# An expert loop with streamed weights, written out, with the gather of the next pair and the addition of the last pair placed between up and down

## The chip, the cores and the metric

The kernel is one program on one core of a Trainium2 chip. The metric is the device time of one execution in microseconds (us). The engines of the core run beside each other, each in its own program order, and meet at semaphores: TensorE (PE; its weight loads are PEld), VectorE (DVE), ScalarE (ACT), GpSimd (POOL) and SyncE (SP), which here does little else than issue DMAs.

## The reference, cut to what matters

The model is a first block and then two layers of a second block. Each of those two layers ends in a mixture of experts, in which every expert chooses its own tokens:

```python
def ec_moe(h, w_router, w_gate, w_up, w_down):
    cap = EC_CAPACITY * n_tok // N_EXPERTS
    aff = softmax(einsum('bnd,de->bne', h, w_router), axis=-1)
    g, idx = lax.top_k(swapaxes(aff, 1, 2), cap)           # each expert takes `cap` tokens
    xs = h[idx]                                            # gather
    hid = silu(xs @ w_gate) * (xs @ w_up)
    ye = (hid @ w_down) * g
    return zeros(n_tok, d).at[idx].add(ye)                 # scatter-add
```

There are 16 experts, the model width and the hidden width are both 1024, and everything is float32. The first layer runs this over 512 latent tokens (64 per expert) and, with the same weights, over 256 context tokens (32 per expert). The second layer runs it over the latent tokens alone. `h` is a normalised row times `1 + scale` plus `shift`; the kernel applies these two after the gather.

## The kernel before, in words

Both expert layers are made by `experts` (L2231), once with the context (`C = 1`, the first expert layer) and once without (`C = 0`, the second). The 16 experts are taken as 8 pairs. The two experts of a pair lie side by side in TensorE's columns (64 each), and the context's tokens, 32 per expert, are multiplied by the same weights in a second run of matmuls.

**Weights.** A pair has 24 chunks of 1 MB: 8 for gate, 8 for up, 8 for down. They go through a ring of 8 slots in SBUF. A matrix is multiplied in two halves (`kh` in `matrix`, L2321), and each half waits for its four chunks, uses them and frees their four slots together at its end by the semaphore `used`. SP (L2289) waits for that and then issues the four loads that refill these slots. So there are two groups of four slots that take turns, and a load can be at most two halves ahead of its use. I call the halves of a pair g0, g1, u0, u1, d0, d1.

**The other work of TensorE in a pair.** The gather (`gather`, L2301) multiplies the token rows by a 0/1 choice matrix and gives the chosen tokens turned, into the PSUM banks 6 and 7. The scatter (`scatter`, L2346) multiplies the transposed gate matrix by the experts' output, one bank at a time, 8 products for the latent tokens and 4 for the context, and DVE adds each to the token's sum (`add`, L2459) before its bank can be used again. There are also transposes of the gates and of the hidden activations.

**The order.** PE, DVE, ACT and SP each run a hardware loop over the pairs (`Fori`). In iteration `pr` PE does: gate, scatter of the pair before, up, gather of the pair after, transposes of gates and hidden, down. The first iteration scatters zeros, and the last one gathers a pair that doesn't exist, so there are 9 gathers and 9 scatters per layer for 8 pairs. DVE does: choice and gate matrices, the additions, `silu(gate) * up` (L2480), then scale and shift of the gathered tokens (`tokens_out`, L2444) in three parts of two operations. ACT does the silu and copies PSUM to SBUF.

Of the kernel before, what the change touches and what calls it, by code (L numbers as in the profile page):

```python
# [7 lines left out]
F32 = mybir.dt.float32  # L8
ALU = mybir.AluOpType
# [56 lines left out]
def constants():  # L66
# [20 lines left out]
    parts["iota"] = np.broadcast_to(np.arange(CAP_L), (P, CAP_L))  # L87
    parts["band"] = np.concatenate([np.where(p[None, :] >= p[:, None], 0, -NEG), np.zeros((P, P + CTX)),
# [23 lines left out]
    second = ["iota", "band"]  # L112
# [590 lines left out]
def first_block(k):  # L703
    nc = k.nc
    stream, c1 = k.stream, k.c1
    with ExitStack() as ctx:
# [9 lines left out]
        k.stream.limit = k.moe_at[0] + RING  # L716
# [964 lines left out]
def norm_tiles(k, nt, x, residual=None, to_next=None, store=None):  # L1681
# [12 lines left out]
    with ExitStack() as ctx:  # L1694
# [9 lines left out]
        with nc.Block() as block:  # L1704
# [94 lines left out]

            @block.sync  # L1800
# [7 lines left out]
    normed.close(nt)  # L1808
    if products_:
        ready.close(2 * nt)  # L1810
        taken.close(2 * nt)
# [51 lines left out]
def layer(k, l, x, mod, a, b):  # L1863
# [7 lines left out]
    with ExitStack() as outer:  # L1871
# [33 lines left out]
        with ExitStack() as inner:  # L1905
            rows = gate_rows(k, k.alloc(inner), l, 0, mod, nw)

            norm_tiles(k, ntq, x, residual=(project_out(k, mixT, z, ntq),) + rows, to_next=(u, mixT, mod, 3))
    with ExitStack() as inner:
        moe = by_token(a)  # L1910
        experts(k, k.alloc(inner), l, x, mod, ntq, moe, u, mixT)
# [314 lines left out]
def expert_chunk(dram, l, pair, j):  # L2226

    return dram["w_exp"][l, pair, j]


def experts(k, sb, l, x, mod, ntq, moe, u, uT):  # L2231

    nc, c, c2 = k.nc, k.c, k.c2
    with_ctx = ntq > NTL
    aff = sb("aff", [P, NT2, N_EXP])
    pos = sb("pos", [P, NT2, N_EXP + 2])
    xsL = sb("xsL", [P, KD, 2, CAP_L])
    xsC = sb("xsC", [P, KD, 2, CAP_C])
    choL = sb("choL", [P, NTL, 2, CAP_L])
    choC = sb("choC", [P, 2, 2, CAP_C])  # L2240
    gatL = sb("gatL", [P, NTL, 2, CAP_L])
    gatC = sb("gatC", [P, 2, 2, 2, 2, CAP_C])
    gtL = sb("gtL", [P, NTL, P])
    gtC = sb("gtC", [P, 2, 2, P])
    hidL = sb("hidL", [P, FF])
    hidC = sb("hidC", [P, BANK])
    htL = sb("htL", [P, KD, P])
    htC = sb("htC", [P, KD // 2, P])
    yeL = sb("yeL", [P, D])
    yeC = sb("yeC", [P, BANK])  # L2250
    with ExitStack() as ctx:
        route(k, k.alloc(ctx), uT, aff, pos, ntq, [moe] + [b[tuple([slice(None)] * len(b.shape))]
                                                           for b in (gatC, yeL, yeC, gtL, gtC)])
    sg = k.sig
    used, choice, gath, xs_, gatd, gtr, gts = (sg[n] for n in ("used", "choice", "gath", "xs", "gatd", "gtr", "gts"))
    silu, hid, htr, hts, yes, scat, added = (sg[n] for n in ("silu", "hid", "htr", "hts", "yes", "scat", "added"))
    inner_v, inner_s = sg["inner_v"], sg["inner_s"]
    base = k.moe_at[l]
    stream = k.stream
    assert stream.taken == base and 24 % RING == 0 and RING == 8  # L2260
    PAIRS = N_EXP // 2
    PER = PAIR_CHUNKS
    C = int(with_ctx)
    NG = 2 + C
    n_sc = 2 * NTL + 4 * C
    GB, UB, CG, CU, MISC = 0, 2, 4, 5, 6

    def slot(j):
        return stream.slot(base + j).rearrange("p (k c) -> p k c", k=4)

    with nc.Block() as block:
        @block.vector
        def _(dve):

            for s in (yes, gtr, htr):
                dve.sem_inc(s.sem, 1)

        @block.sync
        def _(sp):
            stream.issue(sp)  # L2280
            assert stream.issued == base + RING
    for s in (yes, gtr, htr):
        s.close(1)

    with nc.Block() as block:
        @block.sync
        def _(sp):
            def fetch(pr, j, freed):
                sp.wait_ge(used.sem, used.of(freed))  # L2289
                sp.dma_start(slot(j), expert_chunk(k.dram, l, pr, j)).then_inc(stream.landed(base + j)[0], 16)  # L2290
# [5 lines left out]
            for j in range(RING, PER):  # L2296
                fetch(PAIRS - 1, j, 6 * (PAIRS - 1) + j // 4 - 1)

        @block.tensor
        def _(pe):  # L2300
            def gather(n):  # L2301

                pe.wait_ge(choice.sem, choice.of(n))
                for part in range(2):
                    for c_ in range(4):
                        for t in range(NTL):
                            ch = 4 * part + c_
                            mm = pe.matmul(k.ps[:, MISC + part, c_ * P:(c_ + 1) * P], u[:, t, ch * P:(ch + 1) * P],
                                           choL[:, t, :, :].rearrange("p a s -> p (a s)"), start=t == 0,
                                           stop=t == NTL - 1, skip_group_check=True)  # L2310
                    mm.then_inc(gath.sem, 1)
                if C:
                    pe.wait_ge(xs_.sem, xs_.of(NG * (n - 1) + 1))
                    for ch in range(KD):
                        for t in range(2):
                            mm = pe.matmul(k.ps[:, MISC, ch * HD:(ch + 1) * HD], u[:, NTL + t, ch * P:(ch + 1) * P],
                                           choC[:, t, :, :].rearrange("p a s -> p (a s)"), start=t == 0, stop=t == 1,
                                           skip_group_check=True)
                    mm.then_inc(gath.sem, 1)

            def matrix(pr, m, bank, cbank, lhsL, lhsC):  # L2321


                for kh in range(2):
                    for x in range(4):
                        j = 8 * m + 4 * kh + x
                        sem, first = stream.landed(base + j)
                        pe.wait_ge(sem, first + 16 * (PER // RING) * pr)
                    w = [[slot(8 * m + 4 * kh + 2 * half + par) for par in range(2)] for half in range(2)]
                    for kk in range(4):  # L2330
                        for half in range(2):
                            for par in range(2):
                                mm = pe.matmul(k.ps[HD * par:HD * par + HD, bank + half, :], lhsL(4 * kh + kk, par),  # L2333
                                               w[half][par][:, kk, :], start=kh + kk == 0, stop=kh == 1 and kk == 3,
                                               skip_group_check=True)
                    if C:
                        for kk in range(4):
                            for par in range(2):
                                for half in range(2):
                                    q = 32 * (2 * par + half)  # L2340
# [451 lines left out]
```

## Time and profile before

| | us |
|---|---|
| median of 3 runs | 3646.22 |
| lowest and highest of them | 3645.26, 3650.37 |
| the profiled execution's own time | 3648.26 |
| its span, first to last instruction | 3646.5 |
| of it, first expert layer, first gate to last down | 744.8 |
| of it, second expert layer, first gate to last down | 553.9 |

The profiled execution is 2.0 us above the median and its span 1.8 us below its own time; the sums of the prediction are differences and are added to the one or the other. PE is busy for 84% of the span, but that is a mean over stages with different limits, and the two expert layers differ: in the first the DMA engines are busy for 64% of the time, in the second for 85%.

### The profile page before, as it was taken

The page shows a single profiled execution, that of the slowest core. Times are in us where ns is not written, and L with a number is a line of the kernel's source. Part 1 is how long each engine was busy: PE and PEld are TensorE (multiplying, and loading weights), DVE is VectorE, ACT ScalarE, POOL GpSimd, SP SyncE. Part 2 cuts the span into 40 slices and gives each one's busy share as a digit, 9 for nine tenths or more (in the row PEclk, how much of TensorE's full clock was granted, in tenths as well). Part 3 has the DMA queues.
Part 4 walks back from the last instruction along what each step waited for, and adds up shares of the span by engine and source line. Part 5 has one row for each costly group of instructions (what it writes and reads, how often), then busy time and mean ns, then how long its engine had stood idle before and what let it go on. Part 6 is the DMA issues. An engine that isn't in the chain of part 4 may idle for free. (4 is left out here: it accounts for less than half of the span.)

```text
span 3646.5 us, 40876 instructions
## 1 busy us (share of the span) xinstructions
PE 3076.7 (84%) x16584; PEld 1802.4 (49%) x16584; DVE 1279.1 (35%) x2637; ACT 545.2 (15%) x1052; POOL 16.3 (0%) x16
## 2 busy tenths in 40 slices
PE   7377778969999969999599999999489987898885
PEld 6245566538885446674443333333167743333332
DVE  1655323422321038476521111111653743111114
ACT  1200012421110031352100000000112610000000
POOL 0000000000000000000000000000000000000000
PEclk9677589889999979999699999999789988999997
DMA  3020231012222221260146666666221014888883
GB/s 124 12 117 34 82 138 47 30 46 73 77 70 87 81 59 55 96 209 12 46 185 276 276 276 276 276 276 276 104 76 47 5 55 191 362 367 364 348 365 154
DMA packets 92398, 551.63 MB, mean 151 GB/s; under 512 B 24272, under 2 KB 24784, under 8 KB 27248
## 3 DMA queue, kind: packets, MB, share of 16 engines
q1 hardware_dynamic: 92272, 549.89, 39.0%
q8 instruction: 87, 1.43, 0.2%
q14 instruction: 39, 0.32, 0.0%
HBM read 547.76 MB, written 2.10 MB: 151 GB/s over the span
## 5 line engine op out<-in xcount | busy, mean ns | idle before, releaser
L2333 PE MATMUL ps<-ring,xsL 128*64 128x512 f32 x2048 | 473.2, 617 | 65.0 <-DMA ring<-in_w_exp 61.2
L2333 PEld LDWEIGHTS ps<-ring,xsL 128*64 128x64 f32 x2048 | 146.3, 142 | 388.1 <-issue 297.2
L1587 PE MATMUL ps<-hT,ring 128*128 128x264 f32 x1408 | 313.5, 386 | 2.5 <-PEq L272 2.5
L1587 PEld LDWEIGHTS ps<-hT,ring 128*128 128x128 f32 x1408 | 267.4, 190 | 48.4 <-issue 2.7
L2333 PE MATMUL ps<-ring,htL 128*64 128x512 f32 x1024 | 225.0, 594 | 19.3 <-ACT htC L2505 9.9
L2463 DVE TENSOR_TENSOR tokens_a<-tokens_a,ps 128x512 f32<-128x512 f32 x108 | 74.2, 687 | 388.4 <-PE ps L2357 388.4
L286 PE MATMUL ps<-hT,ring 128*128 128x264 f32 x640 | 145.8, 391 | 24.0 <-DMA ring<-in_w 20.1
L1552 PE MATMUL ps<-ring,actT 128*128 128x512 f32 x352 | 154.2, 601 | 7.0 <-PEq L1575 7.0
L2463 DVE TENSOR_TENSOR tokens_b<-tokens_b,ps 128x512 f32<-128x512 f32 x72 | 49.5, 687 | 310.3 <-PE ps L2357 310.3
L2333 PEld LDWEIGHTS ps<-ring,htL 128*64 128x64 f32 x1024 | 73.2, 137 | 160.4 <-issue 160.4
L286 PEld LDWEIGHTS ps<-hT,ring 128*128 128x128 f32 x640 | 123.2, 193 | 46.8 <-DMA ring<-in_w 20.8
L1982 PE MATMUL ps<-tokens_a,ring 128*128 128x384 f32 x416 | 137.8, 494 | 3.7 <-PEq L367 3.7
L2357 PE MATMUL ps<-yeL,gtL 128*128 128x512 f32 x288 | 138.6, 619 | 2.7 <-ACT yeC L2509 1.6
L2341 PE MATMUL ps<-ring,xsC 128*32 128x512 f32 x1024 | 116.5, 595 | 0.0
L2480 DVE TENSOR_TENSOR hidL<-hidL,ps 128x1024 f32<-128x1024 f32 x16 | 19.5, 1221 | 274.8 <-PE ps L2341 164.2
L1552 PEld LDWEIGHTS ps<-ring,actT 128*128 128x128 f32 x352 | 67.9, 193 | 92.9 <-issue 92.9
L1982 PEld LDWEIGHTS ps<-tokens_a,ring 128*128 128x128 f32 x416 | 80.2, 193 | 60.2 <-issue 7.5
L1982 PE MATMUL ps<-tokens_b,ring 128*128 128x256 f32 (+1 forms) x416 | 103.4, 411 | 3.3 <-PEq L1704 3.3
L2100 DVE SCALAR_TENSOR_TENSOR z<-pad,cols,z 128x783 f32<-128x783 f32 (+1 forms) x120 | 101.9, 890 | 2.1
L1632 DVE TENSOR_SCALAR conv<-raw,cols 128x512 f32<-128x512 f32 x44 | 19.4, 484 | 219.3 <-ACTq L192 219.3
L601 ACT COPY probT<-ps 128x1280 f32<-128x1280 f32 (+5 forms) x80 | 81.1, 1014 | 98.7 <-PE ps L492 98.3
L2497 ACT COPY gtL<-ps 128x512 f32<-128x512 f32 x16 | 9.4, 586 | 561.9 <-PE ps L2373 561.9
(483 smaller groups left out, 4020.9 us busy)
## 6 DMA issues: line engine op xcount, KB each, us to landing
ring<-in_w_exp SPq DMA_DIRECT2D x384, 1024.0 KB, 8.7
ring<-in_w SPq DMA_DIRECT2D x73, 1024.0 KB, 4.9
ring<-in_w_mod SPq DMA_DIRECT2D x48, 1024.0 KB, 5.0
h<-in_x SPq DMA_DIRECT2D x2, 2048.0 KB, 8.0
gb<-in_rows SPq DMA_DIRECT2D x8, 512.0 KB, 4.3
out_dram<-h SPq DMA_DIRECT2D x4, 512.0 KB, 2.6
near<-in_bias SPq DMA_DIRECT2D x8, 240.0 KB, 5.2
tables<-in_const SPq DMA_DIRECT2D x2, 672.0 KB, 6.3
```

The costliest lines, as they stand in the source:

```text
L286: mm = pe.matmul(out, lhsT, rhs, start=start, stop=stop, skip_group_check=True)
L601: act.copy(probT[0:u["turn"], i % 2, 0:2 * nt, 0:u["n"]], T[0:u["turn"], 0:2 * nt, 0:u["n"]]).then_inc(pt_ready.sem, 1)
L1552: mm = pe.matmul(k.ps[:, 2 * j + half, :], actT[:, f, P * j:P * j + P], s[:, kk, half * BANK:(half + 1) * BANK], start=f == 0, stop=f == F ...
L1587: mm = pe.matmul(k.ps[:, 4 * (j % 2) + 2 * gv + h, 0:HALF1], w(c_), hT[:, c_, h * HALF1:(h + 1) * HALF1], start=c_ == 0, stop=c_ == KD - 1 ...
L1632: steps.free(dve.tensor_scalar(y, x, cw, None, ALU.mult))
L1982: mm = pe.matmul(ps[:, bank + h, 0:half], w(c_), uT[:, c_, h * half:(h + 1) * half], start=c_ == 0, stop=c_ == KD - 1, skip_group_check=True)
L2100: steps.free(dve.scalar_tensor_tensor(z[:, g, :], src, w, z[:, g, :], ALU.mult, ALU.add))
L2333: mm = pe.matmul(k.ps[HD * par:HD * par + HD, bank + half, :], lhsL(4 * kh + kk, par), w[half][par][:, kk, :], start=kh + kk == 0, stop=kh ...
L2341: mm = pe.matmul(k.ps[q:q + CAP_C, cbank, :], lhsC(4 * kh + kk, par), w[half][par][:, kk, :], start=kh + kk == 0, stop=kh == 1 and kk == 3 ...
L2357: pe.matmul(k.ps[:, MISC + i % 2, :], lhsT, rhs, start=True, stop=True, skip_group_check=True).then_inc(scat.sem, 1)
L2463: dve.tensor_tensor(y, y, k.ps[:, MISC + i % 2, :], ALU.add).then_inc(added.sem, 1)
L2480: dve.tensor_tensor(h[:, :], h[:, :], src, ALU.mult).then_inc(hid.sem, 1)
```

## The change

The loops are written out: each engine's instructions stand in the program once for each of the 8 pairs, and the loads are issued by the same routine as all the other weights (`stream.issue`, on SP). There are now 8 gathers and 8 scatters per layer. Inside a pair PE's order is: gate, up, transposes of gates and hidden, gather of the next pair, scatter of the pair before, down. The gather writes the banks of up (2, 3 and 5), and its scale and shift move from DVE to ACT, 8 operations for the latent tokens and 8 for the context, each with the scale and shift of a channel as scalars ("turned activations"). The gate matrix of the context is kept as one array with its two halves side by side, so that a context product of the scatter uses 64 rows instead of 128 of which 64 are zero; the number of products stays 4. The transposed gates have two buffers. The zeroing of buffers and one block of barriers ahead of the loop are gone. Code behind `if G` (a gather by row DMA) isn't built, since `G = 0`.

```diff
@@ experts: the order on PE, DVE and ACT @@
-            gather(1)
-            with pe.Fori(0, PAIRS) as pr:
-                pe.wait_ge(xs_.sem, xs_.of(NG * pr + NG))
-                matrix(pr, 0, GB, CG, ...)
-                pe.wait_ge(yes.sem, yes.of((1 + C) * pr))
-                scatter(pr)
-                matrix(pr, 1, UB, CU, ...)
-                pe.wait_ge(added.sem, added.of(n_sc * pr + n_sc))
-                gather(pr + 2)
...
+                gather(0)
+            for n in range(PAIRS):
+                pe.wait_ge(xs_.sem, xs_.of(PARTS * (n + 1)))
+                matrix(n, 0, GB, CG, *xs)
+                pe.wait_ge(yes.sem, yes.of(PARTS * n))
+                matrix(n, 1, UB, CU, *xs)
+                turn_gates(n)
+                turn_hidden(n)
+                if n + 1 < PAIRS:
...
+                        gather(n + 1)
+                pe.wait_ge(gts.sem, gts.of(n + 1))
...
+                if n >= 1:
+                    scatter(n - 1)
+                pe.wait_ge(hts.sem, hts.of(PARTS * (n + 1)))
+                if n + 1 < PAIRS:
+                    pe.wait_ge(xs_.sem, xs_.of(PARTS * (n + 2)))
+                matrix(n, 2, UB, CU, ...)
+            pe.wait_ge(yes.sem, yes.of(PARTS * PAIRS))
+            scatter(PAIRS - 1)
...
-                    tick(dve.tensor_tensor(dst, src, sc, ALU.mult))
-                    settle(ticks)
-                    tick(dve.tensor_tensor(dst, dst, sh, ALU.add))
...
+            for n in range(PAIRS):
+                if n + LEAD < PAIRS:
+                    choose(n + LEAD)
+                gate(n)
+                for part in range(PARTS):
...
+                    dve.tensor_tensor(h[:, :], h[:, :], src, ALU.mult).then_inc(hid.sem, 1)
...
+                if n >= 1:
+                    add(n - 1)
...
+            def modulate(n):
+                for part in range(PARTS):
+                    act.wait_ge(xs_turned.sem, xs_turned.of(PARTS * n + part + 1))
+                    for ch in range(KD):
...
+                        steps.free(act.activation(dst[:, ch, :, :]..., psf[:, at:at + m], ACT.Identity,
+                                                  scale=mod[:, 4 * KD + ch, ...], bias=mod[:, 3 * KD + ch, ...]))
+                    steps.tell(xs_.sem)
...
+                if n + 1 < PAIRS:
+                    modulate(n + 1)
+                act.wait_ge(used.sem, used.of(6 * n + 6))
+                act.copy(yeL[:, :], ...).then_inc(yes.sem, 1)
@@ the loads on SP @@
-            with sp.Fori(0, PAIRS - 1) as pr:
-                for j in range(RING, PER):
-                    fetch(pr, j, 6 * pr + j // 4 - 1)
-                for j in range(RING):
-                    fetch(pr + 1, j, 6 * pr + 5 + j // 4)
...
+            stream.issue(sp)
```

PE, one pair of the second expert layer, from the first half of up on, before. `xsL` holds the gathered tokens, `choL` the choice matrix, `gatL` the gates, `hidL` the hidden activations; the matmuls are counted as the kernel writes them (the trace has two for each), and the register rows belong to the loop.

```order
L2333 MATMUL ps<-ring,xsL 64x512 x16
L2367 REGISTER_ALU
L2303 REGISTER_ALU
L2308 MATMUL ps<-choL,tokens_a 128x128 x32
L2370 REGISTER_ALU
L2371 ISA
L2373 MATMUL ps<-const,gatL 128x128 x4
L2385 REGISTER_ALU
L2389 MATMUL ps<-const,hidL 128x128 x8
```

The same engine and place in the changed kernel, a whole pair from gate to down; `yeL` and `gtL` are the scatter's operands.

```order
L2333 MATMUL ps<-ring,xsL 64x512 x64
L2355 MATMUL ps<-const,gatL 128x128 x4
L2368 MATMUL ps<-const,hidL 128x128 x8
L2311 MATMUL ps<-choL,tokens_a 128x128 x32
L2384 MATMUL ps<-yeL,gtL 128x512 x8
L2333 MATMUL ps<-ring,htL 64x512 x32
```

Gate and up now stand in one run of 64 matmuls, and everything that uses no weights from the ring stands in one run before down.

DVE, the second expert layer, from the last addition of a pair to the first scaled tokens, before; `tokens_b` is the sum over the experts.

```order
L2463 TENSOR_TENSOR tokens_b<-tokens_b,ps 128x512
L2477 ISA
L2478 REGISTER_ALU
L2480 TENSOR_TENSOR hidL<-hidL,ps 128x1024
L2447 ISA
L2453 TENSOR_TENSOR xsL<-ps,mod 128x512
L2408 REGISTER_ALU
L2455 TENSOR_TENSOR xsL<-xsL,mod 128x512
```

The same engine in the changed kernel, one pair.

```order
L2428 TENSOR_TENSOR choL<-const_83,pos 128x512
L2428 TENSOR_TENSOR gatL<-const_83,pos 128x512
L2433 TENSOR_TENSOR gatL<-gatL,aff 128x512
L2488 TENSOR_TENSOR hidL<-hidL,ps 128x1024
L2473 TENSOR_TENSOR tokens_b<-tokens_b,ps 128x512 x8
```

The additions moved behind the product with up, and the two operations on `xsL` left DVE; ACT has them in the changed kernel.

## Rows read from the trace of the kernel before

**Rows 1.** Stretches, one for each expert layer: length, busy times, clock, DMA share, GB/s.

```profile
1831.30:2576.10 744.80, 712.17 (x4192) 285.07 (x4192) 138.37 (x224) 54.25 (x70) 0.00 (x0) 0.99 0.64 259
3040.90:3594.80 553.90, 484.33 (x2272) 199.38 (x2272) 92.36 (x128) 38.34 (x39) 0.00 (x0) 0.96 0.85 348
```

**Rows 2.** PE's timeline, first expert layer: start, length, line [idle before, releaser].

```profile
1925.69 7.09 PE L2333 MATMUL ps<-ring,xsL 128*64 128x512 f32 x32 [1.91 <-DMA ring<-in_w_exp]
...
1936.31 7.09 PE L2333 MATMUL ps<-ring,xsL 128*64 128x512 f32 x32
...
1946.90 7.70 PE L2357 MATMUL ps<-yeL,gtL 128*128 128x512 f32 x16
...
1958.34 7.09 PE L2333 MATMUL ps<-ring,xsL 128*64 128x512 f32 x32
...
1979.52 7.41 PE L2308 MATMUL ps<-choL,tokens_b 128*128 128x128 f32 x64
...
1990.29 0.61 PE L2373 MATMUL ps<-const,gatL 128*128 128x128 f32 x4
...
1992.51 1.04 PE L2389 MATMUL ps<-const,hidL 128*128 128x128 f32 x8
...
1995.21 7.09 PE L2333 MATMUL ps<-ring,htL 128*64 128x512 f32 x32 [1.23 <-ACT htC L2505]
...
2018.34 7.09 PE L2333 MATMUL ps<-ring,xsL 128*64 128x512 f32 x32 [1.88 <-DMA ring<-in_w_exp]
```

**Rows 3.** PE's timeline, one pair of the second expert layer.

```profile
3180.13 8.80 PE L2333 MATMUL ps<-ring,xsL 128*64 128x512 f32 x32 [5.67 <-DMA ring<-in_w_exp]
3190.06 7.09 PE L2333 MATMUL ps<-ring,xsL 128*64 128x512 f32 x32 [1.13 <-DMA ring<-in_w_exp]
3197.08 7.70 PE L2357 MATMUL ps<-yeL,gtL 128*128 128x512 f32 x16
3204.71 14.13 PE L2333 MATMUL ps<-ring,xsL 128*64 128x512 f32 x64
3218.77 7.41 PE L2308 MATMUL ps<-choL,tokens_a 128*128 128x128 f32 x64
3227.75 0.66 PE L2373 MATMUL ps<-const,gatL 128*128 128x128 f32 x4 [1.57 <-DVEq L2457]
3228.24 1.04 PE L2389 MATMUL ps<-const,hidL 128*128 128x128 f32 x8
3230.45 13.95 PE L2333 MATMUL ps<-ring,htL 128*64 128x512 f32 x64 [1.18 <-ACT htL L2502]
3249.98 9.71 PE L2333 MATMUL ps<-ring,xsL 128*64 128x512 f32 x32 [5.58 <-DMA ring<-in_w_exp]
```

**Rows 4.** Stretches behind PE waits of 1.96, 5.67, 2.84; clock is third from right.

```profile
2109.10:2119.10 10.00, 8.06 (x30) 0.83 0.95 397
3174.50:3187.50 13.00, 7.37 (x28) 2.31 (x30) 0.00 (x0) 1.01 (x1) 0.00 (x0) 0.74 1.01 425
2917.00:2925.00 8.00, 5.16 (x9) 1.99 (x8) 1.38 (x2) 1.28 (x1) 0.00 (x0) 0.79 0.28 99
```

**Rows 5.** Code loads: 1831 to 1925, then 1925 to 2485 (no code row at all).

```profile
q8 instruction: 4, 0.07, 0.3%
...
q1 hardware_dynamic: 20757, 151.09, 67.0%
```

**Rows 6.** Third load of a group, issued 3190.1 and 3070.6; queue between 3077 and 3079.

```profile
ring<-in_w_exp SPq DMA_DIRECT2D x1, 1024.0 KB, 8.8
...
ring<-in_w_exp SPq DMA_DIRECT2D x1, 1024.0 KB, 10.1
...
q8 instruction: 1, 0.02, 3.0%
```

**Rows 7.** Groups of instructions: count, busy us, mean ns of one.

```profile
L2480 DVE TENSOR_TENSOR hidL<-hidL,ps 128x1024 f32<-128x1024 f32 x16 | 19.5, 1221 | 274.8 <-PE ps L2341 164.2
...
L1794 ACT ACTIVATE tokens_a<-ps,mod 128x128 f32<-128x128 f32 x96 | 34.7, 466 | 0.7 <-PE ps L1720 0.7
```

More of the change, by code:

```diff
@@ L1798, in _ @@
                         steps.tell(moved.sem)
+            if keep is not None:
+                @block.gpsimd
+                def _(pool):
+                    for t in range(nt):
+                        pool.wait_ge(normed.sem, normed.of(t + 1))
+                        pool.dma_start(keep[P * t:P * t + P, :], u[:, t, :]).then_inc(sg["kept"].sem, 16)
             @block.sync
@@ L1808, in norm_tiles @@
     normed.close(nt)
+    if keep is not None:
+        sg["kept"].close(16 * nt)
     if products_:
@@ L2256, in experts @@
+    xs_turned, xs_, gatd, gtr, gts = (sg[n] for n in ("xs_turned", "xs", "gatd", "gtr", "gts"))
     silu, hid, htr, hts, yes, scat, added = (sg[n] for n in ("silu", "hid", "htr", "hts", "yes", "scat", "added"))
[L2257 to L2266, printed above, removed]
@@ L2268, in slot @@
-    def slot(j):
-        return stream.slot(base + j).rearrange("p (k c) -> p k c", k=4)
-    with nc.Block() as block:
[L2272 to L2290, printed above, removed]
-            with sp.Fori(0, PAIRS - 1) as pr:
-                for j in range(RING, PER):
-                    fetch(pr, j, 6 * pr + j // 4 - 1)
-                for j in range(RING):
-                    fetch(pr + 1, j, 6 * pr + 5 + j // 4)
-            for j in range(RING, PER):
-                fetch(PAIRS - 1, j, 6 * (PAIRS - 1) + j // 4 - 1)
+    chunks = [[stream.take() for _ in range(PAIR_CHUNKS)] for _ in range(PAIRS)]
@@ L2318, in gather, with matrix @@
                                            skip_group_check=True)
-                    mm.then_inc(gath.sem, 1)
-            def matrix(pr, m, bank, cbank, lhsL, lhsC):
+                    mm.then_inc(xs_turned.sem, 1)
+            def matrix(n, m, bank, cbank, lhsL, lhsC):
                 for kh in range(2):
[L2325 to L2329, printed above, removed]
+                    first = 8 * m + 4 * kh
+                    for j in range(first, first + 4):
+                        stream.wait(pe, chunks[n][j])
+                    w = [[slot(n, first + 2 * half + par) for par in range(2)] for half in range(2)]
@@ L2394, in _, with scatter @@
-            pe.wait_ge(yes.sem, yes.of((1 + C) * PAIRS))
-            pe.wait_ge(gts.sem, gts.of((1 + C) * PAIRS))
-            scatter(PAIRS)
+            def scatter(n):
+                for i in range(N_SC):
+                    if n >= 1 or i >= 2:
+                        pe.wait_ge(added.sem, added.of(N_SC * n + i - 1))
+                    if i == 1 and G:
+                        pe.wait_ge(indexed.sem, indexed.of(min(n + LEAD + 2, PAIRS)))
+                    t, half = i // 2, i % 2
+                    if t < NTL:
+                        lhsT, rhs = gtL[:, n % 2, t, :], yeL[:, half * BANK:(half + 1) * BANK]
+                    else:
+                        b = slice(HD * half, HD * half + HD)
+                        lhsT, rhs = gtC[b, n % 2, t - NTL, :], yeC[b, :]
+                    pe.matmul(ps[:, MISC + half, :], lhsT, rhs, start=True, stop=True,
+                              skip_group_check=True).then_inc(scat.sem, 1)
@@ L2522, in experts @@
-    stream.taken = stream.issued = base + PER * PAIRS
-    for j in range(PER - RING, PER):
-        stream.freed(base + PER * (PAIRS - 1) + j, used.sem, used.base - 5 + j // 4)
-    stream.limit = k.moe_at[l + 1] + RING if l + 1 < LAYERS else len(stream.chunks)
-def route(k, sb, uT, aff, pos, ntq, zeros):
+                    act.wait_ge(htr.sem, htr.of(PARTS * n + 2))
+                    act.copy(htC[:, :, :], ps[:, CG, :].rearrange("p (k s) -> p k s", k=4)).then_inc(hts.sem, 1)
+                if n + 1 < PAIRS:
+                    modulate(n + 1)
@@ L2531, in route, with _ @@
+        @block.sync
+        def _(sp):
+            stream.issue(sp)
+    used.close(6 * PAIRS)
+    for s in (choice, gatd, gtr, gts):
+        s.close(PAIRS)
+    for s in (xs_turned, xs_, silu, hid, htr, hts, yes):
+        s.close(PARTS * PAIRS)
+    if G:
+        listed.close(PAIRS)
+        indexed.close(PAIRS)
+        fetched.close(32 * PAIRS)
+    scat.close(N_SC * PAIRS)
+    added.close(N_SC * PAIRS)
+def route(k, sb, uT, aff, pos, ntq, moe):
     nc, c, c2 = k.nc, k.c, k.c2
```

353 lines of the change are left out of this document (183 added, 170 removed).

## The prediction

> **What bounds the kernel now.** I read the two expert layers first by stretches [rows 1]: in the first TensorE is busy for 712 of 744.8 us while the DMA engines are at 0.64, in the second TensorE is busy for 484 of 553.9 us and the DMA engines are at 0.85. So the first is bound by TensorE's program order, and the second by weights and order together. Then I read TensorE's timeline for one pair of each layer [rows 2, 3]; the reader is to see there how long each piece takes and which waits end with a DMA.
>
> From these rows come all terms. A half matrix takes 1936.31 - 1925.69 = 10.6 us in the first layer (with the context) and 3197.08 - 3190.06 = 7.0 us in the second. The scatter takes 1958.34 - 1946.90 = 11.4 and 7.6 us, the gather 1990.29 - 1979.52 = 10.8 and, up to its last row, 7.3 us (7.41 with an overlap of about 0.1 like its neighbours'). From the end of the gather to down there are 4.9 us of transposes and waits in the first layer (1995.21 - 1990.29) and 4.4 in the second. **The refill** of a group of four slots has two prices. With an idle queue it lands 12.5 us after its slots were freed: d0 ends at 1995.21 + 10.6 = 2005.8 and g0 of the next pair, which uses the same slots, starts at 2018.34; in the second layer d0 ends at 3230.45 + 7.0 = 3237.5 and g0 starts at 3249.98. With a busy queue it lands 9.9 us after the group before it (g0 at 3180.13, g1 at 3190.06). The 1.9 us of wait at each pair's edge in the first layer are therefore the refill (12.5 - 10.6) and not the loop.
>
> The Trainium skill, in "Runtime: NRT & Kernel Launch", section "Instruction fetch mechanics", says that a taken branch out of the code at hand stalls the engine, and that this is a reason to write loops out. The trace gives it no room: the refill already explains all of the 1.9 us, so by the rows the gain from the missing branch is 0. By the rule it could be at most 14 x 1.9 = 26.6 us.
>
> **The change, part by part.**
>
> *One gather and one scatter less per layer, and a shorter way from up to down.* After up TensorE now turns gates and hidden at once. It waits for DVE's product of 1.22 us [rows 7] plus about 0.2 of signalling, and 12 transposes take 2.7 - 1.23 = 1.5 us [rows 2] (8 of them 0.9): 2.8 us in the first layer and 2.3 in the second, in place of 4.9 and 4.4. The waits for `htC` and for the scale and shift go under gather and scatter.
>
> *Scale and shift on ACT.* 34.7 us for 96 operations of the same form is 0.36 us each [rows 7], so 8 take 2.9 us and the context's 8 narrower ones at most as much. They lie beside the scatter (7.6 and 11.4 us) and cost nothing, except where no scatter stands: in the first pair of each layer TensorE waits some 2.8 to 3.2 us, and at the layer's start 1 us more than now.
>
> *DVE.* The additions, the scatter's pace, are the same instructions; I cost their move at nothing, since the hidden product no longer stands behind them and nothing on DVE is queued for TensorE at that point.
>
> *All work without weights in one place.* This is the term that the diff hides. d0, d1, g0, g1, u0, u1 now follow each other without a pause, and the ring holds only two groups. First layer: g0 waits 1.9 us as now, g1 is just in time (its slots were freed one half plus 1.9 us = 12.5 us earlier), u0 waits 1.9 us again, u1 not. Sum: 48 halves x 10.61 = 509.3; waits 15 x 1.9 = 28.5 (the first pair has one); the stretch between up and down 2.8 + 10.8 + 2.8 in the first pair, 25.0 in six, 14.2 in the last = 180.6. Together 718.4, with 3.4 for the clock after the two waits of 2.8 us 721.8, against 744.8; with start and a dropped block of barriers (+0.9 - 0.5) **-22.6 us**. Per full pair this is 92.5 against 92.65 now: the whole gain is the surplus gather and scatter.
>
> Second layer: here the refill is slower than a half. From the end of d0: 12.5 until g0 lands, then 9.9 for each of g1, u0, u1, then 7.0 for u1, 17.2 between up and down (2.3 + 7.3 + 7.6), 7.0 for d0: 73.5 us, against 69.85 in the pair of [rows 3]. Now, the scatter between gate and up (7.6 us) hides a refill; afterwards it stands where both groups are already full.
>
> *The clock.* Behind the wait of 5.67 us the granted clock falls to its lower level, 1.2 GHz, for a while (mean 0.74 over 13 us [rows 4]; so it is behind all 7 such waits), and g0 takes 8.80 or 9.71 us instead of 7.0 [rows 3]. Now this is free, since g1's weights come 9.9 us after g0's whatever g0 does. Afterwards u0's refill starts at g0's end: 7.0 + 1.8 to 2.7 + 12.5 against 2 x 9.9, that is 1.5 to 2.3 us later; I take 2.0, so 75.5 us per pair. A wait of 2.84 us lowered the clock too (0.79), and waits of about 1.9 us did in 2 of 7 pairs of the first layer (0.83), at about 1.7 us each. Sum of the layer: 36.5 for g0 to u1 of the first pair (4 x 7.0 + 5.5 and 2.9 of waits), 12.8, d0 7.0, six times 75.5, once 68.2 (no gather), d1 7.0 = 584.5 against 553.9, with the start (+1.3 - 0.5) **+31.4 us**.
>
> *Code.* In the loops no code was loaded: 4 code loads while the first pair ran and none in the 560 us behind it [rows 5]. The first layer has 2 x 4192 / 8 = 1048 PE and PEld instructions per pair [rows 1], so one code load per 262. A code load inside a run of weights delays what stands behind it: the third load of a group landed 10.1 us after its issue instead of 8.8 with one code load in the queue, 1.3 us [rows 6]. Written out, the four halves d1, g0, g1, u0, during which the refills are awaited, hold 512 such instructions in the first layer and 256 in the second: 2 and 1 code loads per pair. That is 0 to 2 x 1.3 x 7 = 18 us and 0 to 9 us; not every one falls into a run, so I take two thirds and a little less, 12 and 5, **+17 us**. Longer waits in the first layer can also lower its clock more often, 0 to 10 us; I take 0.
>
> The same section of the Trainium skill has code prefetched in blocks while the one before runs, at a cost that is "mostly hidden". By that rule this term is 0; by the row it is 1.3 us wherever the queue is the bound. For TensorE's own stream the trace agrees (no wait there ends with a code load); for the weights it does not.
>
> Sum: -22.6 + 31.4 + 17 = +25.8. Against the profiled execution (3648.3) that is 3674, against the median, 2.0 lower, 3672.
>
> **The rivals.**
> 1. *Code loads cost nothing*, because they fall where the queue is idle (0.64 busy in the first layer speaks for it, 0.85 in the second and the 1.3 us of [rows 6] against it): -22.6 + 31.4 = +8.8, and if loads issued without the loop's registers land up to 0.2 us earlier in each of the 22 refills of the layers that set a pair's length, +5 to +9: 3651 to 3655. This is also the outcome by the rule on code above.
> 2. *Faster.* TensorE keeps its higher clock through waits of 2.9 us, and code costs nothing: then the second layer is 584.5 - 7 x 2.0 = 570.5, +17.4, and the first loses its 3.4: -22.6 - 3.4 + 17.4 = -8.6: 3638. It decides from the point where g0's half stays at 7.0 us behind its wait. All 7 waits of the trace speak against it.
> 3. *Everything at its upper end*: code 27 in place of 17 and the clock 10 in the first layer: +45.8: 3692.
> 4. *The gather hides nothing because ACT is late*: modulation beyond the scatter would show as a wait ahead of down; 2.9 us against 7.6 leave it no room, and I give it nothing.
>
> **How the numbers follow.** The forecast has 0.52, rival 1 0.25, rival 2 0.07, rival 3 0.16. The time is that of the forecast, 3672. The range leaves out rival 2 and the lower part of rival 1, and goes up to rival 3: 3648 to 3692. A measurement of this kernel tells about 0.2% (7.3 us) from no change. Faster by more is rival 2: 0.07. Within it lies over half of rival 1 and a little of the forecast's lower end: 0.17. Slower: 0.76.
>
> **What would show it.** In the second expert layer of the changed kernel g0, g1, u0 and u1 should each wait for a DMA (about 5.3, then 1 to 3, 3 to 5, and 1 to 3 us), a pair should take 74 to 77 us, and the layer from first gate to last down about 584 to 592; the first about 720 to 735, with waits at g0 and u0 of 1.9 or 3.2 us. Code loads should appear in both. I am wrong if a pair of the second layer takes under 72 us, or if the first layer's pairs lie above 95 or below 90 us.

## The result, and the profile after

The changed kernel takes 3688.07 us (median of 4 runs, 3682.92 to 3690.33) against 3646.45 (before, with a fourth run beside the three of its table): a ratio of 1.0113, 95% interval 1.0100 to 1.0126, so 1.1% slower. Its profiled execution is the lowest of the four, 3682.92 us with a span of 3680.9, that is 34.7 us above the profiled one of before; the medians lie 41.6 us apart.

Stretches of both expert layers of the changed kernel, with the columns of [rows 1]:

```profile
1827.24:2572.83 745.59, 695.80 (x4056) 280.58 (x4056) 93.15 (x157) 80.43 (x175) 0.00 (x0) 0.98 0.66 265
3038.49:3629.12 590.63, 485.83 (x2192) 204.22 (x2192) 61.54 (x84) 49.68 (x88) 0.00 (x0) 0.93 0.80 327
```

The first layer takes as long as before (745.6 against 744.8), although its PE is busy 16.4 us less: the dropped gather and scatter have become waits. The second is 36.7 us longer; it has fewer matmul records (2192 against 2272) but as much busy time, since many of them run slower (below), and its DMA share fell from 0.85 to 0.80.

PE's timeline, one pair of the first layer (answers to [rows 2]):

```profile
2012.09 7.09 PE L2333 MATMUL ps<-ring,xsL 128*64 128x512 f32 x32 [1.80 <-DMA ring<-in_w_exp]
...
2024.20 7.09 PE L2333 MATMUL ps<-ring,xsL 128*64 128x512 f32 x32 [1.45 <-DMA ring<-in_w_exp]
...
2035.12 7.09 PE L2333 MATMUL ps<-ring,xsL 128*64 128x512 f32 x32 [0.26 <-DMA ring<-in_w_exp]
...
2048.70 7.09 PE L2333 MATMUL ps<-ring,xsL 128*64 128x512 f32 x32 [2.92 <-DMA ring<-in_w_exp]
...
2059.29 0.66 PE L2355 MATMUL ps<-const,gatL 128*128 128x128 f32 x4
...
2084.13 7.09 PE L2333 MATMUL ps<-ring,htL 128*64 128x512 f32 x32
```

All four halves of gate and up now wait for weights, 6.4 us in this pair, where only g0 waited before, 1.9 us. From the end of up to down it is 24.8 us (predicted 25.0).

PE's timeline, one pair of the second layer (answers to [rows 3]):

```profile
3108.76 8.88 PE L2333 MATMUL ps<-ring,xsL 128*64 128x512 f32 x32 [5.48 <-DMA ring<-in_w_exp]
3118.70 7.09 PE L2333 MATMUL ps<-ring,xsL 128*64 128x512 f32 x32 [1.05 <-DMA ring<-in_w_exp]
3131.59 9.41 PE L2333 MATMUL ps<-ring,xsL 128*64 128x512 f32 x32 [5.81 <-DMA ring<-in_w_exp]
3141.53 7.09 PE L2333 MATMUL ps<-ring,xsL 128*64 128x512 f32 x32 [0.53 <-DMA ring<-in_w_exp]
3148.54 0.65 PE L2355 MATMUL ps<-const,gatL 128*128 128x128 f32 x4
...
3165.53 13.95 PE L2333 MATMUL ps<-ring,htL 128*64 128x512 f32 x64
3185.18 5.39 PE L2333 MATMUL ps<-ring,xsL 128*64 128x512 f32 x12 [5.69 <-DMA ring<-in_w_exp]
```

Here g0 and u0 each wait over 5 us, and each is stretched behind its wait (8.88 and 9.41 instead of 7.09 us). Pairs 1 to 6 (the first is pair 0; g0 of pair 7 starts at 3565.17) take (3565.17 - 3108.76) / 6 = 76.1 us.

The same over pairs 1 to 6 of either layer, as groups (count, busy us, mean ns of one, idle us before):

```profile
L2333 PE MATMUL ps<-ring,xsL 128*64 128x512 f32 x768 | 178.3, 618 | 35.1 <-DMA ring<-in_w_exp 35.1
...
L2333 PE MATMUL ps<-ring,xsL 128*64 128x512 f32 x768 | 195.4, 667 | 75.7 <-DMA ring<-in_w_exp 75.7
```

Undisturbed, these 768 products take 170.1 us (the fifth and sixth experiments have them so), so the slower halves cost 8.2 us in the first layer's six pairs and 25.3 us in the second's.

Code loads of the changed kernel (packets, MB, share): pairs 1 to 6 of the first layer, then of the second. Behind them the third load of two groups, issued at 2023.6 and at 2035.8, with its us to landing, and the queue while the second of these was under way (2042.3 to 2046):

```profile
q8 instruction: 25, 0.41, 0.3%
...
q8 instruction: 14, 0.23, 0.2%
...
ring<-in_w_exp SPq DMA_DIRECT2D x1, 1024.0 KB, 8.9
...
ring<-in_w_exp SPq DMA_DIRECT2D x1, 1024.0 KB, 10.3
...
q8 instruction: 1, 0.02, 1.7%
```

25 loads in 575 us where [rows 5] had none in 560. The group with one of them on its way took 10.3 - 8.9 = 1.4 us longer to its third load; it is the group that u1 waited 2.92 us for. This is one pair of groups; all of them are compared below, behind the experiments that take the code away.

### The profile page after: what moved, and what is told of

Same layout as the page of the kernel before. It is cut to its first block and busy times, and to the rows that moved or that the text cites. A ratio compares the mean times of both kernels' runs of the same rounds, so it can differ in the third digit from the quotient of the medians.

```text
span 3680.9 us, 38800 instructions
## 1 busy us (share of the span) xinstructions
PE 3057.0 (83%) x16368; PEld 1799.6 (49%) x16368; DVE 1200.7 (33%) x2522; ACT 590.9 (16%) x1230; POOL 10.6 (0%) x6
## 5 line engine op out<-in xcount | busy, mean ns | idle before, releaser
L2333 PE MATMUL ps<-ring,xsL 128*64 128x512 f32 x2048 | 495.0, 639 | 144.2 <-DMA ring<-in_w_exp 138.5
L2333 PEld LDWEIGHTS ps<-ring,xsL 128*64 128x64 f32 x2048 | 172.9, 147 | 465.1 <-issue 459.1
L2384 PE MATMUL ps<-yeL,gtL 128*128 128x512 f32 x256 | 122.1, 614 | 2.7 <-ACT yeC L2532 1.6
L2473 DVE TENSOR_TENSOR tokens_a<-tokens_a,ps 128x512 f32<-128x512 f32 x96 | 66.0, 688 | 123.3 <-PE ps L2384 123.3
L1993 PEld LDWEIGHTS ps<-tokens_b,ring 128*128 128x128 f32 x416 | 80.0, 193 | 25.2 <-issue 4.4
L2530 ACT COPY yeL<-ps 128x1024 f32<-128x1024 f32 x16 | 16.2, 1012 | 382.6 <-PE ps L2341 235.8
```

Source lines behind the costliest of these rows:

```text
L1993: mm = pe.matmul(ps[:, bank + h, 0:half], w(c_), uT[:, c_, h * half:(h + 1) * half], start=c_ == 0, stop=c_ == KD - 1, skip_group_check=True)
L2333: mm = pe.matmul(ps[HD * par:HD * par + HD, bank + half, :], lhsL(4 * kh + kk, par), w[half][par][:, kk, :], start=kh + kk == 0, stop=kh = ...
L2384: pe.matmul(ps[:, MISC + half, :], lhsT, rhs, start=True, stop=True, skip_group_check=True).then_inc(scat.sem, 1)
L2473: dve.tensor_tensor(y, y, ps[:, MISC + i % 2, :], ALU.add).then_inc(added.sem, 1)
```

## The experiments

Times are medians; the two last columns are the stretches from first gate to last down in the profiled execution. Each ratio is to runs of the kernel before made beside that experiment (medians 3649.39 us for 1 to 4, 3649.87 for 5 to 8, 3648.27 for 9 to 11), not to the first row. A profiled execution isn't the median one: those of 3, 8 and 9 lie 5.6, 3.4 and 4.3 us above their medians, that of the changed kernel 5.2 below.

| kernel | us | ratio to before, interval | first layer | second layer |
|---|---|---|---|---|
| before | 3646.45 | | 744.8 | 553.9 |
| changed | 3688.07 | 1.0113 (1.0100 to 1.0126) | 745.6 | 590.6 |
| 1 old order, written out | 3664.62 | 1.0040 (1.0024 to 1.0055) | 750.5 | 562.7 |
| 2 new order, in a loop | 3663.14 | 1.0033 (1.0023 to 1.0043) | 732.2 | 583.6 |
| 3 fillers ahead of g0, u0 | 3680.64 | 1.0079 (1.0059 to 1.0099) | 740.5 | 592.1 |
| 4 scatter put back | 3615.30 | 0.9909 (0.9884 to 0.9934) | 716.4 | 544.5 |
| 5 second, fillers fitted | 3652.38 | 1.0009 (1.0000 to 1.0019) | 728.8 | 573.5 |
| 6 fourth, in a loop | 3595.94 | 0.9855 (0.9838 to 0.9871) | 706.7 | 538.5 |
| 7 code on GpSimd | 4154.30 | 1.1385 (1.1366 to 1.1404) | 747.2 | 558.6 |
| 8 sixth, fillers | 3599.96 | 0.9862 (0.9846 to 0.9879) | 708.9 | 539.0 |
| 9 only TensorE in a loop | 3662.43 | 1.0038 (1.0026 to 1.0051) | 728.2 | 587.5 |
| 10 only TensorE written out | 3686.33 | 1.0109 (1.0088 to 1.0129) | 747.9 | 591.1 |
| 11 changed, again | 3688.46 | 1.0113 (1.0096 to 1.0130) | 747.5 | 590.4 |

### Code and order apart: 1, 2, 9, 10, 11

The first writes out the loops of before and leaves all else:

```diff
-            with pe.Fori(0, PAIRS) as pr:
+            for pr in range(PAIRS):      # likewise on SP, DVE, ACT
```

> The kernel before with its four loops written out and nothing else changed: the same order, the same instructions, surplus gather and scatter kept. Theory C (code loads delay the refills that TensorE awaits, about 1.3 us for each that falls into a run of weights): in this order only g0 and, in the second layer, g1 are awaited, so fewer refills can be hit than in the changed order: first layer +5 (744.8 to about 750), second +10 (553.9 to about 564), together 3646 + 8 to 25, likeliest 3661. Rival O (only the order matters, code is prefetched at no cost): 3646 within 4 us, and both layers within 2 us of before.

Its two stretches:

```profile
1832.81:2583.33 750.52, 711.90 (x4192) 289.24 (x4192) 138.39 (x224) 43.99 (x62) 0.00 (x0) 0.99 0.64 258
3045.26:3607.91 562.65, 484.23 (x2272) 206.62 (x2272) 92.50 (x128) 28.03 (x31) 0.00 (x0) 0.96 0.84 344
```

The same PE work as [rows 1] takes 5.7 and 8.8 us longer, where 5 and 10 were expected; the program takes 15 to 18 us more. With the order untouched, that code is free (rival O) falls.

The second goes the other way, the changed order in a loop (and, with it, one buffer of turned gates that ScalarE copies):

```diff
-            for n in range(PAIRS):
-                ...
+            def body(n, first=False, last=False):
+                ...
+            body(0, first=True)
+            with eng.Fori(0, PAIRS - 2) as r:
+                body(r + 1)
+            body(PAIRS - 1, last=True)
```

> The changed kernel with pairs 1 to 6 of each layer in a hardware loop on TensorE, VectorE and ScalarE; the first and the last pair and the loads of SyncE stay written out; one buffer of turned gates with a copy on ScalarE beside down in place of the alternating two. Same order on TensorE, no surplus gather or scatter. Theory C: in the loop's later iterations no code load hits a refill; first layer's pairs 92.5 to 93.5 us instead of 95 to 97, second layer's 73.5 to 75.5 instead of 76.1; 3665 (3656 to 3676). Rival O: as the changed kernel, 3683 to 3690, with its pairs of 95 to 97 and 76 us. If a branch at the loop's end stalls TensorE, every pair's first wait is longer than the refill by that.

Code loads in pairs 1 to 6 of its first layer; then the same groups as above, of the first layer and of the second:

```profile
q8 instruction: 4, 0.07, 0.0%
```

```profile
L2350 PE MATMUL ps<-ring,xsL 128*64 128x512 f32 x768 | 173.5, 605 | 22.5 <-DMA ring<-in_w_exp 22.4
...
L2350 PE MATMUL ps<-ring,xsL 128*64 128x512 f32 x768 | 191.6, 656 | 72.4 <-DMA ring<-in_w_exp 72.4
```

With 4 code loads in place of 25 the waits of the first layer's six pairs go from 35.1 to 22.5 us, and the clock costs 3.4 instead of 8.2 us; the layer is 13.4 us shorter. In the second it is 7.0 us. 22.5 / 6 = 3.75 us a pair is the 2 x 1.9 of the prediction, so the order was worked out right; what was added to it came with the written-out form.

The ninth and tenth leave only TensorE, or all but TensorE, in the loop:

> As the second experiment, but only TensorE runs pairs 1 to 6 in a hardware loop; VectorE and ScalarE are written out. Theory C with the code of TensorE as its cause (4056 of the first layer's some 4400 PE, PEld, DVE and ACT instructions, counting PE and PEld once each, are its own): as with all three in the loop, 3660 to 3667. Rival (the code of the other engines counts as much): 3672 to 3680.

> The complement: VectorE and ScalarE in the loop, TensorE written out. Theory C with TensorE's code: as the changed kernel in all, 3682 to 3690, first layer 742 to 748, second 588 to 592. Rival (the other engines' code counts as much): 3672 to 3680. Rival 2 (a loop is faster for another reason than code loads, for example waits against registers): not told apart from the first.

> The changed kernel once more, on the same chip and in the same rounds as the two before, so that their differences are free of the spread between rounds: 3682 to 3690.

Stretches of the ninth:

```profile
1827.90:2556.09 728.19, 689.39 (x4056) 271.46 (x4056) 93.12 (x157) 87.82 (x191) 0.00 (x0) 0.99 0.67 270
3025.14:3612.63 587.49, 487.36 (x2192) 194.76 (x2192) 61.54 (x84) 54.62 (x96) 0.00 (x0) 0.93 0.80 329
```

Stretches of the tenth:

```profile
1828.97:2576.87 747.90, 695.51 (x4056) 280.08 (x4056) 93.11 (x157) 87.83 (x191) 0.00 (x0) 0.98 0.66 264
3043.23:3634.28 591.05, 484.95 (x2192) 203.06 (x2192) 61.57 (x84) 54.62 (x96) 0.00 (x0) 0.93 0.80 327
```

It is TensorE's code: looping it alone gives 3662.4, looping the others alone 3686.3, beside 3688.5 for the changed kernel on the same chip. In the second layer, however, the ninth's stretch is only 3.1 us shorter than the changed kernel's, where the second's was 7.0, though it has as few code loads left (2 in pairs 1 to 6, where the changed kernel has 14); what makes that difference stays open.

These two leave one rival: a loop might be quicker by some other means than its missing code loads. The traces of the changed kernel and of the second experiment settle it. The refill of a group is the time from the end of the half that frees it to the start of the half that waited for it. Sorted by whether a code load passed in that time, the means are, in us (number of refills):

| refill awaited by | written out, no code load | written out, one code load | in the loop, no code load |
|---|---|---|---|
| first layer, g0 | 12.6 (5) | 13.4 (2) | 12.5 (7) |
| first layer, u0 | 12.5 (5) | 13.4 (3) | 12.5 (8) |
| second layer, g1 | 15.5 (5) | 17.1 (2) | 15.5 (7) |
| second layer, u0 | 12.5 (6) | 14.0 (2) | 12.4 (8) |

Without a code load a refill takes as long written out as in the loop; with one it takes 0.8 to 1.6 us longer. In the first layer's pairs 1 to 6 ten awaited refills of the changed kernel met a code load, and they took 13.8 us in the mean against 12.6 for those without: about 12 us in all, where the waits differ by 35.1 - 22.5 = 12.6.

The Trainium skill, "Runtime: NRT & Kernel Launch", section "Instruction fetch mechanics", has the crossing into the next block of code "mostly hidden". For TensorE's own stream the traces agree (its waits end with weights), but for the weights that share the DMA engines they don't: 26 of the 40 us by which the changed kernel is slower on that chip go with TensorE's code. The same section's stall behind a taken branch does not show: in the first layer of the second experiment g0 waits 1.7 to 2.0 us at the pairs' edges, in the written-out kernel 1.8 to 3.1, and the refill of g0, behind the edge, takes 12.5 us like that of u0 inside the body. A stall shorter than that wait would lie under it and is not excluded.

### The clock: 3, 5, 8

```diff
+                    if kh == 0 and 6 * n + m > 1 and m < 2:
+                        for i in range(2 if C else 5):
+                            pe.matmul(ps[:, bank, :], c("ident"), u[:, i % NTL, 0:BANK], start=True, stop=True, ...)
```

> The changed kernel with products that nobody reads (5 in the second layer, 2 in the first, into the bank that gate or up is about to overwrite) ahead of g0 and u0, so that TensorE is not idle while it waits for these weights. Theory K (the fall of the clock behind the waits at g0 delays u0's refill by about 2 us per pair, and the other way round): in the second layer g0 and u0 take 7.0 to 7.5 us instead of 8.7 to 9.9, the pair 73.5 to 74.5 us instead of 76.1, the layer 13 us less; in the first layer 0 to 8 us less; 3668 (3660 to 3678). Rival (the clock is hidden because the weights set the pace): the halves are shorter, the waits as much longer, 3682 to 3690.

PE's timeline, second layer:

```profile
3188.38 7.09 PE L2337 MATMUL ps<-ring,xsL 128*64 128x512 f32 x32 [1.05 <-DMA ring<-in_w_exp]
3198.30 8.78 PE L2337 MATMUL ps<-ring,xsL 128*64 128x512 f32 x32 [2.84 <-DMA ring<-in_w_exp]
3207.02 4.56 PE L2329 MATMUL ps<-tokens_a,const 128*128 128x512 f32 x10
3211.51 7.09 PE L2337 MATMUL ps<-ring,xsL 128*64 128x512 f32 x32
```

g0 now takes 7.09 us, but g1's wait grew to 2.84 us and g1 is stretched in its place; and the 4.56 us of fillers ahead of u0 are longer than its wait (there is none left behind them), so they delay it. The layer did not move, and the experiment decides nothing for it; the program's 3680.6 us lies between what theory and rival had expected. In the first layer, where two fillers fit, every half behind pair 0 took 10.66 us and the layer 5.1 us less. So the fifth, on the loop of the second experiment, fits fillers to each wait:

```diff
+                matrix(n, 0, GB, CG, *xs, fill=(0, 0) if first else (2, 0) if C else (5, 3))
...
+                matrix(n, 1, UB, CU, *xs, fill=(0, 0) if first else (2, 0) if C else (3, 3))
```

> The changed order in a hardware loop (as in the second experiment) with products that nobody reads ahead of the halves, now as many as fit each wait and into a bank that is free: 5, 3, 3, 3 (0.88 us each) ahead of g0, g1, u0, u1 in the second layer, 2 ahead of g0 and u0 in the first. Theory K (behind each wait the clock falls, the half is 1.4 to 3 us longer, and u0's refill comes later by that): all halves of the second layer take 7.1 us, waits and fillers together 5.5, 2.9, 2.9, 2.9, the pair 73.5 instead of 74.9 us and the layer 572 instead of 583.6; first layer 3 to 6 us shorter (three halves that took 12.1 to 12.4 us); 3647 to 3652 instead of 3663. Rival (the weights alone set the pace of the pair): pairs of 74.9 us as without the fillers, 3658 to 3664.

PE's timeline of a pair of its second layer:

```profile
3240.75 7.09 PE L2353 MATMUL ps<-ring,xsL 128*64 128x512 f32 x32 [0.89 <-DMA ring<-in_w_exp]
3247.76 2.84 PE L2344 MATMUL ps<-tokens_a,const 128*128 128x512 f32 x6
3250.70 7.09 PE L2353 MATMUL ps<-ring,xsL 128*64 128x512 f32 x32
3257.71 2.84 PE L2344 MATMUL ps<-tokens_a,const 128*128 128x512 f32 x6
3260.65 7.09 PE L2353 MATMUL ps<-ring,xsL 128*64 128x512 f32 x32
...
3314.02 2.37 PE L2353 MATMUL ps<-ring,xsL 128*64 128x512 f32 x10 [0.97 <-DMA ring<-in_w_exp]
```

This pair takes 3314.02 - 3240.75 = 73.3 us; pairs 1 to 6 take 73.5 in the mean, against 74.9 in the second experiment. The layer loses 10.1 us, the first layer 3.5, the program 10.8 (3652.4, at the edge of the 3647 to 3652 expected). So the clock behind a wait is worth 1.4 us a pair in this order, and the rival (only the weights set the pace) falls.

> The sixth experiment plus two products that nobody reads ahead of g0 in the first layer, in its wait of 1.9 us. Theory K: the halves behind that wait that took 12.2 to 12.4 us (three of seven written out) take 10.66: 2 to 5 us less than the sixth experiment, 3597 to 3602. Rival: the wait of g0 is as long as before and the two products push it, 0 to +3 us.

The eighth gained nothing (708.9 against 706.7 us in the first layer, the median 4.0 us more): in the sixth kernel none of the halves behind g0's wait of 1.7 to 2.4 us was slowed, so there was nothing to save. Of the 2.2 us, 1.7 are a slowed g0 in pair 0, ahead of any filler. The layer came out as its rival had it, 0 to 3 us longer.

### The order alone, and a faster kernel: 4, 6

```diff
                 matrix(n, 0, GB, CG, *xs)
                 pe.wait_ge(yes.sem, yes.of(PARTS * n))
+                if n >= 1:
+                    scatter(n - 1)
                 matrix(n, 1, UB, CU, *xs)
...
-                if n >= 1:
-                    scatter(n - 1)
@@ gather: the context's part first; the latent part into the scatter's banks @@
-                        mm = pe.matmul(psf[:, UB * BANK + ch * P:UB * BANK + (ch + 1) * P], ...
+                        mm = pe.matmul(psf[:, MISC * BANK + ch * P:MISC * BANK + (ch + 1) * P], ...
```

> The changed kernel, written out, with the scatter of the pair before put back between gate and up, and the gather of the latent tokens into the two banks of the scatter instead of those of up (the context's part first), so that its scale and shift stand beside down. Still no surplus gather and scatter. Theory O+C (most of the second layer's loss is that a refill is no longer hidden by the scatter): second layer's pair 68 to 70 us instead of 76.1, layer 540 to 550 against 590.6; first layer 716 to 730 against 745.6; 3620 (3610 to 3634), faster than both kernels. Rival C alone (the loss is code loads, the order is worth nothing): 3675 to 3690 with pairs of 75 to 76 us.

> The order of the fourth experiment (scatter between gate and up, no surplus gather and scatter, transposes ahead of the gather) with pairs 1 to 6 of each layer in a hardware loop. Theory O+C: the written-out order ran at 716.4 and 544.5 us; without the code loads of the loop's pairs the first layer loses 4 to 7 us, the second 6 to 9 (pairs of 67.7 to 68.5 instead of 69.6): 3601 to 3606 instead of 3615. Rival O (code is free): 3613 to 3618.

Stretches of the fourth:

```profile
1832.65:2549.05 716.40, 687.94 (x4056) 274.13 (x4056) 93.22 (x156) 80.33 (x175) 0.00 (x0) 0.99 0.68 275
3016.66:3561.16 544.50, 473.12 (x2192) 198.76 (x2192) 62.00 (x84) 49.63 (x88) 0.00 (x0) 0.95 0.87 355
```

Stretches of the sixth, and PE's timeline of a pair of its second layer:

```profile
1832.74:2539.47 706.73, 683.02 (x4056) 269.45 (x4056) 93.20 (x156) 80.44 (x175) 0.00 (x0) 1.00 0.69 279
3003.11:3541.65 538.54, 475.30 (x2192) 191.90 (x2192) 62.01 (x84) 49.67 (x88) 0.00 (x0) 0.95 0.87 358
```

```profile
3205.39 9.23 PE L2351 MATMUL ps<-ring,xsL 128*64 128x512 f32 x32 [5.55 <-DMA ring<-in_w_exp]
3215.31 7.09 PE L2351 MATMUL ps<-ring,xsL 128*64 128x512 f32 x32 [0.69 <-DMA ring<-in_w_exp]
3222.32 7.70 PE L2396 MATMUL ps<-yeL,gtL 128*128 128x512 f32 x16
3229.96 14.01 PE L2351 MATMUL ps<-ring,xsL 128*64 128x512 f32 x64
```

Written out like the changed kernel and with the same work, the new place of the scatter and of the gather's result is worth 29.2 us in the first layer and 46.1 in the second. Of that 7.4 and 4.6 us lie in pair 0 (90.31 to 82.88 us, 70.27 to 65.72), where down no longer waits for ScalarE and runs at the full clock, and, in the first layer, g0 does too; the rest lies in the main in the later pairs, where u0 waits no more and u1 little, because a refill lands while PE scatters. In a loop 9.7 and 6.0 us more come off, in the first layer more than the 4 to 7 expected; the program's 3595.9 us lies below the 3601 to 3606 expected. The sixth kernel keeps the good parts of the change (no surplus gather and scatter, both transposes ahead of the gather) and beats both: 1.5% faster than before.

### Code that nobody waits for: 7

```diff
+        @block.gpsimd
+        def _(pool):
+            for h in range(1, 6 * PAIRS + 1):
+                for _ in range(350 if C else 190):
+                    pool.wait_ge(used.sem, used.of(h))
```

> The kernel before, its loops kept; only GpSimd, idle in these stages, gets a long row of waits written out (350 per half in the first layer and 190 in the second, each on the count of halves done that the half at hand has just reached). They move no data and nobody waits for them, but their code has to be loaded: about as many code loads as the written-out order had (50 against 44 more). Theory C: the refills that TensorE awaits are late as in the written-out kernel: first layer +4 to +10, second +6 to +14; 3660 to 3672. Rival 1 (code loads of an engine delay that engine alone): 3646 to 3651 as before. Rival 2 (written-out code costs TensorE through its own fetching): the same 3646 to 3651.

The time of the program says nothing here: GpSimd came so late through its waits that the next stage started late (the second layer's first gate at 3416 us instead of 3041) and the end too. The stretches can be read; behind them GpSimd's code loads in each (34 and 25; before had 2 and 1):

```profile
1832.10:2579.27 747.17, 713.94 (x4192) 285.50 (x4192) 138.42 (x224) 54.24 (x70) 0.00 (x0) 0.99 0.64 259
3416.17:3974.76 558.59, 484.63 (x2272) 199.60 (x2272) 92.49 (x128) 38.32 (x39) 0.00 (x0) 0.96 0.84 346
```

```profile
q14 instruction: 34, 0.28, 0.1%
...
q14 instruction: 25, 0.20, 0.1%
```

+2.4 and +4.7 us, below the 4 to 10 and 6 to 14 expected. Its loads are half as large (0.20 MB in 25) and did not keep step with the refills. The second layer's rise fits theory C in kind; in the first one more half was slowed than before (1.7 us), so nothing is left to tell. I count it as inconclusive.

## Why the prediction was right, and where it was not

**The order was sized right.** Half, gather, scatter and the way from up to down came as worked out (24.8 and 17.0 us against 25.0 and 17.2). In the second layer a pair of this order takes 73.5 us without the clock (predicted 73.5) and 74.9 with it and without code (75.5); the layer 583.6 (584.5). In the first the waits without code are 3.75 us a pair (3.8). One step was circular and came out right: that the refill and not the loop makes the 1.9 us at a pair's edge was read from a refill that itself ends at that edge. The row that was missing is u0's refill inside the body of the second experiment, 12.5 us like g0's. That the work without weights, put in one place, hides nothing while both groups are full is what the fourth experiment undoes, and together with the gather's place it is worth 75 us.

**Code.** The count was right (25 and 14 loads in six pairs; 24 and 12 by 4 and 2 a pair) and the price was near (0.8 to 1.6 us a refill against 1.3). The term of 12 + 5 measured 13.4 + 7.0 us between the written-out and the looped form, though part of the 13.4 is clock (4.8 of it), and the looped form still writes out two pairs. Rival 1 falls.

**The failed term is the clock of the first layer.** The prediction expected 721.8 us, 733.8 with code, and pairs below 95 us; measured are 745.6 and (2492.91 - 1917.55) / 6 = 95.9, past the mark that it had set for being wrong. The missing 11.8 us: waits add up to 42.7 us over the layer instead of 28.5, of which 12 had been given to code, so 2.2; slowed halves cost 8.2 us in pairs 1 to 6, where the text had 0 to 10 and took 0; in pair 0 the two halves behind waits of 2.6 and 2.8 us took 13.21 and 13.39 instead of 10.66, that is 5.3 instead of 3.4. That is 12.3; the half us too much lies in small differences of the halves and of the way from up to down. The step was inconsistent by its own row: if 2 of 7 waits of 1.9 us lower the clock at 1.7 us each [rows 4], then the 15 waits that the text itself gave to this order cost 15 x 2/7 x 1.7 = 7.3 us, not 0. That comes near the 8.2, but partly by luck, for waits of another length lowered the clock. Of the layer's waits for weights, 7 were of 1.7 to 2.1 us, and no half behind them was slowed; 8 were of 2.4 us and more, and 5 halves were. Seven of these 8 had met a code load. So the mechanism that the prediction named (longer waits lower the clock more often) is what the trace shows, and it was taken at nothing without a reason, although the code term beside it made the waits longer. One of the five, behind u0's wait of 2.54 us in pair 1 (its latent part takes 8.78 us instead of 7.09), and the stretch from there on:

```profile
1941.33 8.78 PE L2333 MATMUL ps<-ring,xsL 128*64 128x512 f32 x32 [2.54 <-DMA ring<-in_w_exp]
```

```profile
1941.00:1953.00 12.00, 11.67 (x60) 4.09 (x64) 0.00 (x0) 0.00 (x0) 0.00 (x0) 0.86 0.80 337
```

The third-last figure is the granted clock, 0.86 over 12 us where 1 is 2.4 GHz: part of the stretch ran at the lower level (1.2 GHz), behind an idle TensorE.

**The clock of the second layer** was taken at 2.0 us a pair; the fifth experiment takes 1.4 away. Rival 2 (the clock stays high) falls: all seven g0 behind waits of 5.5 to 5.7 us were stretched.

**Rival 3** is the nearest of the rivals. By the profiled executions +34.7 us stand between the forecast's +25.8 and its +45.8; by the medians +41.6 is nearer to it than to the forecast. Its 10 us for the clock of the first layer nearly came (8.2), its 27 us for code did not. That the time lies in the range is owed to this: the range went up to rival 3. **Rival 4** (ScalarE late) is not seen but where the text had it, 2.76 and 3.19 us ahead of down in each layer's first pair; the profile names no releaser there, but in the first layer ScalarE's last scale and shift ends at 1891.5 and down starts at 1891.7.

**What is left.** By the medians the forecast was 16 us short (3672 against 3688.07). By the profiled execution the forecast of 3674 was 9 us short: 11.8 and 1.1 from the layers, less 4 from the first layer's earlier start. That start moves by several us between kernels that are alike up to there (1827.2 and 1828.7 in two profiles of the changed kernel, 1832.0 in the third experiment), so it is not shown to be the change's. The other 7 us are that the median lies 5 us above the profiled execution, where that of before lay 2 us below. Runs of one kernel spread by as much (the kernel before from 3641.9 to 3656.5 us in the 14 runs beside experiments 1 to 4), so no term is sought for them.

## What to carry to other kernels

With a ring of few slots, look at where the work that needs no weights stands: it hides a refill only if a slot is free while it runs, so spread it between the loads' users instead of gathering it in one place. Where an engine waits for streamed weights, try its code in a loop: written out, each code load that met a refill here made it 0.8 to 1.6 us longer. And once a change is found to add to waits, charge each of them with the share of clock falls that the trace shows behind waits of that length, and ask whether another term makes them longer still.

## What the runs showed of the hardware

- Products that nobody reads, run in waits for weights, kept TensorE's clock up and shortened the program by 10.8 us (second against fifth experiment). They have to be fitted to each wait: in the third experiment 4.56 us of them outlasted u0's wait and delayed u0.
- A long row of waits on GpSimd (the seventh kernel's page counts 12,962 instructions more) held up the stages behind it: the second layer's first gate came 375 us later, though the waits moved no data.
- A loop edge on TensorE cost nothing that could be seen beside a refill: g0 waits 1.7 to 2.0 us at the edges of the second experiment's first layer, and the refill of u0, with no edge ahead of it, takes as long as g0's (12.5 us). A stall shorter than that wait would not show.
- In these traces one code load of TensorE on its way during a refill made the refill 0.8 to 1.6 us longer (the table behind the tenth experiment).
